# Entry to the second block: order of parting, root table loads and constant matmuls

**Profile.** One profiled execution on the slowest core, in us unless ns is written; L12 is line 12 of the kernel. 1 busy time (PEld: TensorE's weight loads), 2 busy tenths in 40 slices (PEclk: granted clock), 3 DMA queues, 4 the chain that ended last, 5 costly groups with the idle time before them and its releaser, 6 DMA issues.

```text
span 1890.1 us, 20927 instructions
## 1 busy us (share of the span) xinstructions
PE 1491.1 (79%) x8857; PEld 943.6 (50%) x8857; DVE 601.9 (32%) x757; ACT 461.4 (24%) x653; POOL 97.8 (5%) x88
## 2 busy tenths in 40 slices
PE   4968899876776666766766657767989999989998
PEld 2866577422222122221322212216889987978887
DVE  2475756300000000000000000006655546655553
ACT  3442452200000000000000000005554445654442
POOL 1554200000000000000000000000000000000000
PEclk8987899888767888778788788778999999999999
DMA  9522587899999999999999999995355536334440
GB/s 345 161 89 89 178 262 300 332 426 428 429 428 428 428 429 429 428 429 429 429 427 428 429 429 428 428 416 195 134 200 196 194 134 217 112 140 178 179 178 23
DMA packets 97876, 565.31 MB, mean 299 GB/s; under 512 B 4780, under 2 KB 6072, under 8 KB 73240
## 3 DMA queue, kind: packets, MB, share of 16 engines
q1 hardware_dynamic: 95080, 555.81, 72.8%
q0 software_dynamic: 2112, 7.06, 1.2%
q10 hardware_dynamic: 624, 1.57, 0.2%
HBM read 563.37 MB, written 1.05 MB: 299 GB/s over the span
## 4 chain that ended last, share of the span: by engine, by line
PE 45%; DMA 42%; DVE 7%; ACT 4%; issue 2%; POOL 0%; SPq 0%; DVEq 0%; ACTq 0%; POOLq 0%
DMA ring_b<-in_w_exp_up_dram 20%; DMA ring_b<-in_w_exp_down_dram 20%; PE PS L2019 11%; PE PS L2020 10%; PE PS L2021 10%; PE PS L2325 3%; PE PS L2349 3%; PE PS L2002 2%; DVE parts L1261 1%; DMA ring_a<-in_w_exp_up_dram 1%; DMA ring_a<-in_ada_w_dram 1%; ACT parts L783 1%; PE PS L2153 1%; PE PS L2293 1%; DVE arena L1378 1%
## 5 line engine op out<-in xcount | busy, mean ns | idle before, releaser
L1261 DVE TENSOR_TENSOR parts<-ring_a,parts 128x2048 fp32r<-128x2048 f32 (+1 forms) x101 | 231.1, 2292 | 167.4 <-ACT parts L783 167.0
L2325 PE MATMUL PS<-ring_a,arena 128*32 128x512 f32 x1232 | 180.7, 716 | 115.4 <-DMA ring_a<-in_w_exp_up_dram 65.3
L783 ACT ACTIVATE parts<-ring_a 128x2048 fp32r<-128x2048 f32 (+1 forms) x101 | 191.5, 1900 | 182.9 <-PE PS L2021 182.8
L2325 PE MATMUL PS<-ring_b,arena 128*32 128x512 f32 x768 | 127.8, 799 | 97.4 <-DMA ring_b<-in_w_exp_up_dram 64.3
L1672 DVE TENSOR_TENSOR arena<-PS,arena 128x512 f32<-128x512 f32 x16 | 11.1, 691 | 567.1 <-PE PS L2325 567.1
L2325 PEld LDWEIGHTS PS<-ring_a,arena 128*32 128x32 f32 x1232 | 36.2, 120 | 251.7 <-DMA ring_a<-in_w_exp_up_dram 105.3
L1006 ACT ACTIVATE arena<-PS 128x512 f32<-128x512 f32 x16 | 9.6, 597 | 562.1 <-PE PS L2325 562.1
L2019 PE MATMUL PS<-parts,hT 128*128 128x512 f32 (+1 forms) x352 | 132.2, 376 | 15.8 <-DVE parts L1261 7.8
L2019 PE MATMUL PS<-hT,parts 128*128 128x256 f32 x448 | 128.0, 286 | 9.8 <-POOL hT L666 9.8
L2349 PE MATMUL PS<-ring_b,arena 128*32 128x512 f32 x720 | 97.7, 675 | 41.1 <-DMA ring_b<-in_w_exp_down_dram 41.0
L2020 PE MATMUL PS<-parts,hT 128*128 128x512 f32 (+1 forms) x352 | 129.2, 367 | 0.0
(11 more groups left out here) (325 smaller groups left out, 2149.8 us busy)
## 6 DMA issues: line engine op xcount, KB each, us to landing
ring_a<-in_w_exp_gate_dram SPq DMA_DIRECT2D x45, 2048.0 KB, 25.5
ring_b<-in_w_exp_down_dram SPq DMA_DIRECT2D x45, 2048.0 KB, 26.3
ring_a<-in_w_exp_up_dram SPq DMA_DIRECT2D x32, 2048.0 KB, 25.6
ring_b<-in_w_exp_up_dram SPq DMA_DIRECT2D x32, 2048.0 KB, 26.5
ring_a<-in_w_exp_down_dram SPq DMA_DIRECT2D x16, 2048.0 KB, 26.5
ring_b<-in_w_exp_gate_dram SPq DMA_DIRECT2D x16, 2048.0 KB, 23.3
ring_a<-in_w_up_dram SPq DMA_DIRECT2D x16, 2048.0 KB, 7.7
ring_a<-in_w_down_dram SPq DMA_DIRECT2D x16, 2048.0 KB, 7.6
```

The source lines that it names most:

```text
L783: act.activation(part_of(c, 0), raw(c), ACT.Copy).then_inc(chunk_high, 1)
L1261: dve.tensor_tensor(part_of(c, 1), raw(c), part_of(c, 0).bitcast(F32), ALU.subtract)\
L2325: ins = mm(PS[32 * j:32 * j + 32, side, :], xe[:, 2 * q + kk, :], w[:, kk, j * NB:(j + 1) * NB], start=q == 0 and kk == 0, stop=q == 3 and ...
```

**Old kernel.**

| | us |
|---|---|
| median of 3 runs | 1887.99 |
| lowest and highest | 1887.36, 1896.19 |
| the profiled execution's own time | 1891.86 |
| its span in the trace | 1890.1 |
| TensorE matmuls busy in it | 1491.1 (79%) |
| VectorE busy | 601.9 (32%) |
| ScalarE busy | 461.4 (24%) |
| mean granted TensorE clock | 0.874 |

**Reference program.**

```python
def first_block(x, ...):
    ...
    x = x + gate2 * expert_choice_ffn(h, w_router[l], w_exp_gate[l], w_exp_up[l], w_exp_down[l])
    return x

def rms_norm_2(x, g):
    xf = x.astype(jnp.float32)
    y = xf * lax.rsqrt(jnp.mean(xf * xf, axis=-1, keepdims=True) + RMS_EPS)
    return (y * g.astype(jnp.float32)).astype(x.dtype)

def gmlp_spatial_gating(h, w_in, ln_g, ln_b, w_s, b_s, w_out):
    uv = jax.nn.gelu(h @ w_in)
    u, v = jnp.split(uv, 2, axis=-1)
    v = layer_norm(v, ln_g, ln_b)
    ...
    return (u * gate) @ w_out
```

**Modification.** Behind the experts ScalarE makes one root of a value that nobody needs yet, which loads the root table there; another such load comes behind the last gelu, and the one that stood further on goes by the same helper. ScalarE and VectorE part half slabs C_V+2 and C_V+3 together, before the second tile is turned. VectorE no longer parts C_V before the first tile's mean, but after it. TensorE makes five matmuls of constants into a PSUM bank that holds nothing needed, before the first tile's transposes, and five more after them.

```diff
--- before.py
+++ after.py
@@ -1012,9 +1012,14 @@
                 act.wait_ge(hid_turned, e + 1)
                 act.activation(hidT.rearrange("p i m -> p (i m)"), PS[:, 0, :], ACT.Copy).then_inc(hidT_ready, 1)
 
+            def load_roots(n):
+
+                act.activation(std[:, n, 0:1], std[:, 0, 0:1], ACT.Sqrt)
+
             expert(0, True)
             with act.Fori(1, NE) as e:
                 expert(e)
+            load_roots(2)
 
             def turn_tile(job, t, scale=None, dst=hT):
 
@@ -1042,9 +1047,8 @@
             split_to(C_V + 1)
             turn_tile("nT2t0", 0, vcol[:, V_GA0:V_GA0 + 8])
             norm(2, 1)
-            split_to(C_V + 2)
+            split_to(C_V + 3)
             turn_tile("nT2t1", 1, vcol[:, V_GA0:V_GA0 + 8])
-            split_to(C_V + 3)
             gelu("vt0", V, 0)
             split_to(C_U + 2)
             gelu("vt1", V, 1)
@@ -1056,6 +1060,7 @@
             turn_tile("pTt0", 0)
             split_to(C_AM + 2)
             gelu("ut1", U, 1)
+            load_roots(3)
             split_to(C_AM + 3)
             turn_tile("pTt1", 1)
 
@@ -1230,7 +1235,7 @@
             attended("bo1")
             b_softmax(5)
 
-            act.activation(std[:, 5, 0:1], std[:, 4, 0:1], ACT.Sqrt)
+            load_roots(5)
             b_turned(5)
             sum_rows("bo45")
             attended("bo45")
@@ -1703,14 +1708,12 @@
                                                        op0=ALU.mult, op1=ALU.subtract)
                     ins.then_inc(psum_drained[pair(job)], 1)
 
-            split_to(C_V)
             norm(2, 0)
             split_to(C_V + 1)
             turn_tile("nT2t0", 0, vcol[:, V_GA0:V_GA0 + 8])
             norm(2, 1)
-            split_to(C_V + 2)
+            split_to(C_V + 3)
             turn_tile("nT2t1", 1, vcol[:, V_GA0:V_GA0 + 8])
-            split_to(C_V + 3)
 
             for t in range(T):
                 for half in range(2):
@@ -2362,6 +2365,12 @@
                 expert(e)
             expert(NE - 1, last=True)
 
+            def spin(n):
+
+                for _ in range(n):
+                    mm(PS[:, 2, 0:S], crep[:, 0:4, :].rearrange("p k c -> p (k c)"),
+                       crep[:, :, :].rearrange("p k c -> p (k c)"), start=True, stop=True)
+
             def norm_tile(n, t):
 
                 job = f"nT{n}t{t}"
@@ -2401,7 +2410,9 @@
                 wait_drained(pe, f"svt{t}")
                 turn(f"pTt{t}", [U[:, t, k * P:(k + 1) * P] for k in range(KD)])
 
+            spin(5)
             norm_tile(2, 0)
+            spin(5)
             wait_drained(pe, "nT2t0")
             tile_pass("vt0", C_V, 0, hT, between={1: lambda: norm_tile(2, 1)})
             wait_drained(pe, "nT2t1")
```

**Estimate beforehand.** TensorE, busy without a gap behind the second block's first product, was taken to carry along any shift of its end. 7.6 us from that product, with its start 0.4 us earlier, made 8.0 us; forecast 1880.2 us, range 1876.5 to 1886.

**Outcome.** Run time stayed within half a per cent, down by 0.34%.

| | before | after |
|---|---|---|
| median of 14 runs each, us | 1889.13 | 1883.64 |
| lowest and highest, us | 1885.87, 1896.19 | 1880.11, 1886.15 |
| profiled execution: span, us | 1890.1 | 1882.9 |
| mean granted TensorE clock | 0.874 | 0.881 |

The ratio of the times is 0.9966, with a 95% interval of 0.9955 to 0.9977: 6.4 us faster (0.0034 x 1889), within 4.3 to 8.5 us. The two medians themselves differ by 5.5 us.

The account below looks back on a forecast made before the run.

Parts of the forecast that it names:

- The wait goes: Inside the second block's first product: TensorE's 3.65 us wait goes, last low part ready at about 1292, its matmuls about 1293.
- The entry 0.4 us earlier: Ahead of the second block's first product: it begins at about 1284.1 us, 0.4 us earlier, as the moved root table frees about 0.9.
- what is taken back: Ahead of that product: half of about 0.9 us, by C_V's low part behind the mean and five constant matmuls holding the transposes.
- The clock stays high: Second block's first product: constant matmuls in the waits keep the clock, so it costs 12.1 us against 19.7, 7.6 us less.
- a gain near 6 us: Ahead of that product: if the remaining gap of about 2 us loses the clock, some 2 us of the gain are lost.
- The later root table costs nothing and gives nothing: The later root table load was hidden already; nothing is counted for it.
- The way to a slower kernel: Product's second tile: denser matmuls cost the high clock, its 48 matmuls run at 0.43 us, adding about 9.5 us, giving 1889.5.

**Why the prediction was mostly right, and where it was wrong.**

**The main cause.** The kernel became 6.4 us faster (4.3 to 8.5) because the last half slab of the first product of the second block is parted before the second tile is turned. Before, TensorE waited 3.65 us for it inside that product and came back at half clock. With this reordering alone the kernel was 7.7 us faster than before (ratio 0.9959, interval 0.9944 to 0.9974), and with all of the change but it the runs show no difference (0.9992, 0.9980 to 1.0004). In the traces the stretch from the first tile's first square to the product's first gelu took 29.84 us before, 24.50 us with the change, 24.74 us with the reordering alone, and 29.71 us with everything else alone.

**The wait goes: right.** The prediction had the last low part ready at about 1292 us and its matmuls at about 1293. It was ready at 1290.68 us, and TensorE worked from 1283.05 to 1298 us without a gap. The slow matmuls behind that wait went with it: the product took 14.94 us instead of 19.70.

**The entry 0.4 us earlier: right in size.** The prediction had the root table's load, moved behind the experts, free about 0.9 us, and half of it taken back. From the first square to the product's first matmul it was 10.14 us before and 9.56 us after, 0.6 us less. The root followed the second square's end by 0.42 us instead of the 1.3 us with the 1.28 us table load between, so the root came 0.9 us earlier. Of this 0.3 us was taken back, since VectorE now made the low part that was moved behind the mean (2.28 us) and the next (2.29 us) in a row before it could turn the tile. The traces of all six kernels agree: 9.56 to 9.74 us in the four with these two moves, with constants or without, and 10.12 and 10.14 us in the two without them. The Trainium skill, page "ScalarE: Activation LUTs", section "What ACT_TABLE_LOAD costs", gives about 1283 ns for such a load; the 1.28 us of these traces agree.

The prediction charged part of what is taken back to the first five constant matmuls, which were to hold the transposes. In the changed kernel they ended well before, and TensorE idled 1.66 us ahead of the transposes. In the traced execution with eleven constants in the second wait the experts' last matmuls ran slowly and ended later. There the first five constants did hold the transposes, until 4.30 us after the first square instead of 3.04 us, and still the entry took only 9.74 us: VectorE's part of the turned tile began 7.33 us after the first square, against 7.30 us. The last 0.15 us was the eleven constants, which ran on into the product's start.

**The clock stays high: wrong. This is the step that failed.** The prediction had ten constant matmuls keep the clock over both waits, and the product at 12.1 us. It took 14.94 us. The second five ran from 1277.46 to about 1279.8 us, and 3.27 us of idle time followed, longer than the about 2 us that were forecast, since TensorE came to the transposes earlier than forecast. The product then began at a granted clock of 0.50 and got the full clock only at about 1289.3 us. Without any constants it took 14.50 us, and the kernel's ratio to before was 0.9960, beside 0.9966 with them. With eleven instead of the second five the granted clock stayed at 1.00 and the product took 12.28 us in the trace, almost the 12.1 us of the forecast. So the idea was sound and the dose too small: some 2.8 us (14.94 less 12.1) of the 8.0 us forecast weren't had, the case that the prediction named as a gain near 6 us. The forecast range, up to 1886 us, covers that case.

On the two speeds: the Trainium skill, page "TensorE: Matmul & The Clock Gate", section "Wait — 56ns, not 53.3ns?", gives 426.7 ns from one matmul of 512 columns to the next at 1.2 GHz and 215.7 ns at 2.4 GHz. The traces show the first (0.43 us); at full clock these fp32r matmuls came every 0.23 us, a little more, and for this kernel that figure holds.

**The later root table costs nothing and gives nothing: right.** The prediction counted nothing for the load put behind the last gelu. From the first square after the gated product's first tile to the next norm's first square it was 3.95 us before (1353.66 to 1357.61) and 3.95 us after (1347.43 to 1351.38).

**The way to a slower kernel: didn't come.** The prediction's worst case was that denser matmuls lose the clock in the product's second tile. They didn't: the granted clock was 1.00 over the whole of 1298 to 1350 us, with TensorE busy all the time.

**The sum.** 8.0 us were forecast, 5.3 us stand in the stretch of the traces, and 6.4 us (4.3 to 8.5) were timed, or 5.5 us by the two medians. What they differ by lies inside the interval. The prediction's 1880.2 us is 0.2 us above its own sum, 1888.0 less 8.0. The part behind the stretch varies from one execution to the next: it took between 584.1 and 586.6 us in the traces of the four kernels that have the same code there. The clock adds to this: behind a wait of 3.65 us, 7 matmuls ran slow in the kernel before and 14 with everything but the reordering, at 0.2 us each, so a difference of 1 us between two traces says little.

**What to carry to other kernels.**

When two engines prepare operands in the written order, look for the operand that stands behind a step which itself waits for the consumer: here a half slab stood behind a turn that waited for TensorE's transposes in the middle of the product. ScalarE parted it at about 1286 us in the changed kernel without waiting for data, and only at 1295.37 us in the kernel before. Moving it cost nothing that the traces show. Filling a wait to hold TensorE's clock pays only if what stays idle is short enough: five constant matmuls, 2.3 us, in a wait of 5.6 us gave nothing, eleven saved 2.5 us of the trace, so measure the whole wait first and size the filling from it.

**What the hardware showed that was not expected.**

- The length of an idle gap alone didn't say what the clock would be. Ahead of the first tile's transposes gaps of 1.62 and 1.66 us kept it. Some 90 us further on, ahead of a later norm's transposes, the same gap of 2.15 us kept it in the changed kernel, and with eleven constants the clock fell while the transposes ran, which then took 1.65 us instead of 1.07:

```profile
1368.90 1.07 PE L2005 MATMUL PS<-consts,xn 128*128 128x128 f32 x8 [2.15 <-DVE xn L1282]
1365.83 1.65 PE L2005 MATMUL PS<-consts,xn 128*128 128x128 f32 x8 [2.15 <-DVE xn L1282]
```

- With everything but the reordering, after a gap of 2.71 us the first matmul still ran at the full clock (the second followed 0.30 us later) and the clock fell just after, so that the product's next matmuls took 0.43 us each.
- What filled the time ahead of the product's gap counted little in the two executions that tell: a gap of 3.27 us after constants and one of 5.42 us without them ended in a product of 14.94 and 14.50 us.
- Where the transposes ran at half clock (1.97 us instead of 1.09, after a gap of 4.73 us) the product's start was not later for it than VectorE's chain made it: 10.12 us from the first square, against 10.14 us before.
